# x and the final scale loaded during the expert loop; the last stage's sums by turns on VectorE and TensorE

### What does this kernel compute?

```python
h = rmsnorm(x, norm_ffn)
# each token: one of 4 groups, then 2 of its 8 experts, with gates g0, g1
yb = (silu(xe @ w_gate[e]) * (xe @ w_up[e])) @ w_down[e]   # per expert
x = x + g0 * yb0 + g1 * yb1
y = x * rsqrt(mean(x * x) + eps) * norm_final
```

### Which lines change?

`matrix1` stays allocated, and the tiles of the last stage are laid out in the two matrix buffers. After its last weight load, SyncE waits for the last pass of the groups to be done and then issues the nine loads of x and that of the scale. In `combine`, the odd tiles are summed by TensorE, into PSUM: x times the identity, plus each of the two halves of y times a diagonal matrix of gates that VectorE makes at the start. VectorE sums the even tiles as before. The normalized tile is written over x instead of over y.

```diff
+                sp.wait_ge(down_done, STRIPPED)
+                t["final"].load_x(sp, t)
...
+class FinalTiles:
+    def __init__(self, nc, matrix):
+        low, high = (m[:, :, :].rearrange("p j n -> p (j n)") for m in matrix)
...
+        self.x = [rows(high, i * D_MODEL) for i in range(TILES)]
+        self.g_final = rows(high, TILES * D_MODEL)
+        after_x = (TILES + 1) * D_MODEL
+        in_high = (STRIPS * WEIGHT_COLS - after_x) // both
+        self.y = [pair(high, after_x + i * both) for i in range(in_high)] + [pair(low, i * both) for i in range(TILES - in_high)]
...
+    def load_x(self, sp, t):
+        for i in range(TILES):
+            n = rows_of(i)
+            sp.dma_start(self.x[i][0:n, :], t["x_mid"][i * P:i * P + n, :]).then_inc(self.x_in[i], 16)
+        sp.dma_start(self.g_final, row_broadcast(t["norm_final"])).then_inc(self.gain_in, 16)
...
+        bank = [ctx.enter_context(nc.psum_tensor(f"com_bank{n}", [P, D_MODEL], F32)) for n in range(BANKS)]
+        def on_tensor(i):
+            return i % 2 == 1
+        def sum_of(i):
+            return bank[i // 2] if on_tensor(i) else x[i]
...
+                for i in range(1, TILES, 2):
+                    for c in range(TOP_K):
+                        last = v_.tensor_scalar(gate_on[:, 2 * i + c, :], ident[:, :], t["gates"][:, 2 * i + c:2 * i + c + 1], None, ALU.mult)
+                    last.then_inc(spread, 1)
...
+                    v_.scalar_tensor_tensor(x[i][0:n, :], sum_of(i)[0:n, :], stat[0:n, s + 2:s + 3], g_final[0:n, :], ALU.mult, ALU.mult).then_inc(normed[i], 1)
+                dve.wait_ge(gain_in, 16)
                 add(0)
-                dve.wait_ge(gain_in, 16)
-                for i in range(1, TILES):
-                    add(i)
-                    norm(i - 1)
+                for i in range(TILES - 1):
+                    if not on_tensor(i + 1):
+                        add(i + 1)
+                    norm(i)
                 norm(TILES - 1)
+            @block.tensor
+            def _(pe):
+                for i in range(1, TILES, 2):
+                    out = bank[i // 2]
+                    pe.wait_ge(spread, i // 2 + 1)
+                    pe.wait_ge(x_in[i], 16)
+                    pe.wait_ge(y_in[i], 16)
+                    for at in HALVES:
+                        mm(out[:, at], ident[:, :], x[i][:, at], start=True, stop=False)
+                        for c in range(TOP_K):
+                            last = mm(out[:, at], gate_on[:, 2 * i + c, :], y[i][:, c, at], start=False, stop=(c == TOP_K - 1))
+                    last.then_inc(summed[i], 1)
...
-                act.dma_start(x[0][:, :], t["x_mid"][0:P, :]).then_inc(x_in[0], 16)
-                act.dma_start(g_final[:, :], row_broadcast(t["norm_final"])).then_inc(gain_in, 16)
-                for i in range(1, TILES):
-                    n = rows_of(i)
-                    act.dma_start(x[i][0:n, :], t["x_mid"][i * P:i * P + n, :]).then_inc(x_in[i], 16)
...
+                    nc.scalar.activation(squares[0:n, :], sum_of(i)[0:n, :], ACT.Square, accum_out=stat[0:n, s:s + 1]).then_inc(squared, 1)
...
+            if phase is experts:
+                t["expert"].matrix.append(late_ctx.enter_context(nc.sbuf_tensor("ex_matrix1", [P, STRIPS, WEIGHT_COLS], F32)))
+                t["final"] = FinalTiles(nc, t["expert"].matrix)
...
-            if phase is experts:
-                late_ctx.close()
```

More of the change, by code:

```diff
@@ L1887, in experts @@
         w = t["expert"]
-        w.matrix.append(sb("matrix1", [P, STRIPS, WEIGHT_COLS]))
         m = t["mix"]
@@ L2259, in _, with rows_of, rows, pair @@
                     v_.tensor_copy(y[0][:, HALF_D:D_MODEL], up_bank[0][:, :]).then_inc(y_hi, 1)
+def rows_of(i):
+    return min(P, N_TOKENS - i * P)
+class FinalTiles:
+    def __init__(self, nc, matrix):
+        low, high = (m[:, :, :].rearrange("p j n -> p (j n)") for m in matrix)
+        both = TOP_K * D_MODEL
+        def rows(flat, first):
+            return flat[:, first:first + D_MODEL]
+        def pair(flat, first):
+            return flat[:, first:first + both].rearrange("p (c d) -> p c d", c=TOP_K)
+        self.x = [rows(high, i * D_MODEL) for i in range(TILES)]
[3 more added lines that the diff above has]
+        self.y = [pair(high, after_x + i * both) for i in range(in_high)] + [pair(low, i * both) for i in range(TILES - in_high)]
+        first = (TILES - in_high) * both
+        self.squares = rows(low, first)
+        by_gate = TILES * TOP_K * P
+        self.gate_on = low[:, first + D_MODEL:first + D_MODEL + by_gate].rearrange("p (i n) -> p i n", n=P)
+        self.gain_in, self.x_in = nc.alloc_semaphore("com_gain_in"), [nc.alloc_semaphore(f"com_x_in{i}") for i in range(TILES)]
+    def load_x(self, sp, t):
[3 more added lines that the diff above has]
+        sp.dma_start(self.g_final, row_broadcast(t["norm_final"])).then_inc(self.gain_in, 16)
 def combine(nc, t, ident):
@@ L2269, in sem @@
             return phase_semaphore(nc, t["phase_sems"], f"com_{name}")
[L2271 to L2275, removed]
+        f = t["final"]
+        x, y, g_final, squares, gate_on, gain_in, x_in = f.x, f.y, f.g_final, f.squares, f.gate_on, f.gain_in, f.x_in
+        eps, stat = sb("eps", [P, 1]), sb("stat", [P, 3 * TILES])
+        HALVES = (slice(0, 512), slice(512, D_MODEL))
+        BANKS = 4
+        bank = [ctx.enter_context(nc.psum_tensor(f"com_bank{n}", [P, D_MODEL], F32)) for n in range(BANKS)]
+        y_in = [sem(f"y_in{i}") for i in range(TILES)]
+        eps_set, spread, added, inverted = sem("eps_set"), sem("spread"), sem("added"), sem("inverted")
+        summed, squared, rooted = [sem(f"summed{i}") for i in range(TILES)], sem("squared"), sem("rooted")
         normed, tails_in, stored = [sem(f"normed{i}") for i in range(TILES)], sem("tails_in"), sem("stored")
-        def rows_of(i):
-            return min(P, N_TOKENS - i * P)
+        def on_tensor(i):
+            return i % 2 == 1
+        def sum_of(i):
+            return bank[i // 2] if on_tensor(i) else x[i]
         with nc.Block() as block:
@@ L2288, in _ @@
                 new = slice(WINDOW - DEC_SEQ, WINDOW)
-                for out_name, rows in (("sw_k_new", "swk_all"), ("sw_v_new", "swv_all")):
-                    sp.dma_start(t[out_name][:, new, :], t[rows][SEQ:N_TOKENS, :].rearrange("(b t) f -> b t f", t=DEC_SEQ)).then_inc(tails_in, 16)
+                for out_name, source in (("sw_k_new", "swk_all"), ("sw_v_new", "swv_all")):
+                    sp.dma_start(t[out_name][:, new, :], t[source][SEQ:N_TOKENS, :].rearrange("(b t) f -> b t f", t=DEC_SEQ)).then_inc(tails_in, 16)
                 for i in range(TILES):
@@ L2293, in _ @@
                     sp.wait_ge(normed[i], 1)
-                    sp.dma_start(t["y_all"][i * P:i * P + n, :], y[i][0:n, 0, :]).then_inc(stored, 16)
+                    sp.dma_start(t["y_all"][i * P:i * P + n, :], x[i][0:n, :]).then_inc(stored, 16)
                 sp.wait_ge(tails_in, 32)
@@ L2308, in add @@
                     v_.scalar_tensor_tensor(x[i][0:n, :], y[i][0:n, 0, :], t["gates"][0:n, 2 * i:2 * i + 1], x[i][0:n, :], ALU.mult, ALU.add).then_inc(added, 1)
-                    dve.wait_ge(added, i + 1)
-                    v_.scalar_tensor_tensor(x[i][0:n, :], y[i][0:n, 1, :], t["gates"][0:n, 2 * i + 1:2 * i + 2], x[i][0:n, :], ALU.mult, ALU.add).then_inc(summed, 1)
+                    dve.wait_ge(added, i // 2 + 1)
+                    v_.scalar_tensor_tensor(x[i][0:n, :], y[i][0:n, 1, :], t["gates"][0:n, 2 * i + 1:2 * i + 2], x[i][0:n, :], ALU.mult, ALU.add).then_inc(summed[i], 1)
                 def norm(i):
@@ L2316, in norm @@
                     dve.wait_ge(inverted, i + 1)
-                    v_.scalar_tensor_tensor(y[i][0:n, 0, :], x[i][0:n, :], stat[0:n, s + 2:s + 3], g_final[0:n, :], ALU.mult, ALU.mult).then_inc(normed[i], 1)
+                    v_.scalar_tensor_tensor(x[i][0:n, :], sum_of(i)[0:n, :], stat[0:n, s + 2:s + 3], g_final[0:n, :], ALU.mult, ALU.mult).then_inc(normed[i], 1)
+                dve.wait_ge(gain_in, 16)
                 add(0)
-                dve.wait_ge(gain_in, 16)
-                for i in range(1, TILES):
-                    add(i)
-                    norm(i - 1)
+                for i in range(TILES - 1):
+                    if not on_tensor(i + 1):
+                        add(i + 1)
+                    norm(i)
                 norm(TILES - 1)
+            @block.tensor
+            def _(pe):
+                mm = nc.tensor.matmul
+                for i in range(1, TILES, 2):
[8 more added lines that the diff above has]
+                    last.then_inc(summed[i], 1)
             @block.scalar
             def _(act):
-                act.dma_start(x[0][:, :], t["x_mid"][0:P, :]).then_inc(x_in[0], 16)
-                act.dma_start(g_final[:, :], row_broadcast(t["norm_final"])).then_inc(gain_in, 16)
-                for i in range(1, TILES):
-                    n = rows_of(i)
```

(5 more changed lines are left out.)

### What did one profiled run look like?

One profiled execution on the slowest core, in us unless ns is written; L12 is line 12 of the kernel. 1 busy time (PEld: TensorE's weight loads), 2 busy tenths in 40 slices (PEclk: granted clock), 3 DMA queues, 4 the chain that ended last, 5 costly groups with the idle time before them and its releaser, 6 DMA issues. The chain is left out here.

```text
span 1888.7 us, 28626 instructions
## 1 busy us (share of the span) xinstructions
PE 1564.9 (83%) x11257; PEld 772.2 (41%) x11257; DVE 555.7 (29%) x1686; ACT 419.4 (22%) x893; POOL 236.0 (12%) x289
## 2 busy tenths in 40 slices
PE   7689999899988788787466699849999999998850
PEld 3345444455544365555333355533333332332220
DVE  1122222266666412333222255540010010010007
ACT  1012111155555412222111133301100100100003
POOL 2000100000000076764000000000100110110000
PEclk9889999999999969999678799959999999999985
DMA  9968998721322099996599633219999999999939
GB/s 311 322 223 294 301 309 291 177 62 51 112 90 73 24 337 335 350 350 247 207 412 413 263 107 116 95 37 410 405 413 418 400 398 415 407 398 421 409 133 355
DMA packets 136678, 514.14 MB, mean 272 GB/s; under 512 B 24681, under 2 KB 65321, under 8 KB 106153
## 3 DMA queue, kind: packets, MB, share of 16 engines
q1 hardware_dynamic: 110376, 340.36, 47.8%
q0 software_dynamic: 23664, 167.00, 24.8%
q10 hardware_dynamic: 2528, 5.24, 0.8%
HBM read 463.44 MB, written 116.23 MB: 307 GB/s over the span
## 5 line engine op out<-in xcount | busy, mean ns | idle before, releaser
L421 PE MATMUL a_bank<-a_w_in,a_x_t 128*128 128x512 f32 (+1 forms) x576 | 232.7, 565 | 6.6 <-DVE a_x_t L352 5.9
L864 POOL DMA_INDIRECT lat_turned_pages<-cache_blocks,lat_block_index x128 | 121.3, 947 | 396.2 <-DVE lat_row_index L1026 357.6
L2055 PE MATMUL ex_up_bank<-ex_matrix,ex_x_t 128*32 128x512 f32 x1376 | 159.0, 606 | 12.5 <-DMA ex_matrix<-w_up 12.5
L421 PEld LDWEIGHTS a_bank<-a_w_in,a_x_t 128*128 128x128 f32 x576 | 110.1, 192 | 124.1 <-issue 100.8
L2055 PE MATMUL ex_gate_bank<-ex_matrix,ex_x_t 128*32 128x512 f32 x1376 | 152.9, 593 | 0.1
L1563 PE MATMUL mix_bank<-mix_w_out,mix_o_t 128*128 128x512 f32 x288 | 130.9, 614 | 1.5 <-ACT mix_o_t L1636 0.8
L672 ACT ACTIVATE b_scores<-b_scores,b_low 128x256 f32<-128x256 f32 (+7 forms) x128 | 99.1, 774 | 112.6 <-DVE b_low L718 111.8
L925 PE MATMUL lat_sum_bank<-lat_rows,lat_probs_t 128*64 128x128 f32 x1024 | 69.5, 285 | 37.2 <-DVE lat_probs_t L1053 34.4
L624 PE MATMUL b_turn<-ident,b_scores 128*128 128x128 f32 x576 | 86.5, 280 | 15.5 <-ACT b_probs_t L681 10.9
L2055 PEld LDWEIGHTS ex_up_bank<-ex_matrix,ex_x_t 128*32 128x32 f32 x1376 | 44.9, 112 | 120.3 <-issue 103.2
L2080 PE MATMUL ex_gate_bank<-ex_matrix,ex_hidden_t 128*32 128x512 f32 x688 | 92.1, 595 | 1.9 <-DVE ex_hidden_t L2219 0.8
(11 more groups left out here) (371 smaller groups left out, 1859.5 us busy)
## 6 DMA issues: line engine op xcount, KB each, us to landing
ex_matrix<-w_gate SPq DMA_DIRECT2D x62, 1024.0 KB, 11.0
ex_matrix<-w_up SPq DMA_DIRECT2D x62, 1024.0 KB, 11.7
ex_matrix<-w_down SPq DMA_DIRECT2D x62, 1024.0 KB, 12.5
sw_v_new<-state_sw_v POOLq DMA_DIRECT2D x32, 1020.0 KB, 16.9
sw_k_new<-state_sw_k POOLq DMA_DIRECT2D x32, 1020.0 KB, 19.8
win_k_t<-window_k_t SPq DMA_DIRECT2D x8, 2560.0 KB, 16.2
win_v<-window_v SPq DMA_DIRECT2D x8, 2560.0 KB
com_y<-expert_rows SPq DMA_DIRECT2D x8, 1024.0 KB, 23.8
```

Of the source, the lines that this page charges most:

```text
L421: last = mm(proj[n][:, 0:width], x_t[:, k, :], w_in[:, k, c0:c0 + width], start=(k == 0), stop=(k == KC - 1))
L864: gp.indirect_dma_start(out=turned_pages[s][b][:, d, :, :].rearrange("p a n -> p (a n)"), out_offset=None, in_=t["cache_blocks"], in_offse ...
L2055: last = mm(banks[p][strip(j), :], x_t[p][:, k, strip(j)], chunk(m, j, k, 0), start=(k == 0), stop=(k == KC - 1))
```

### How fast was the old version?

| what | value |
|---|---|
| median of three runs | 1892.95 us |
| the profiled execution's own time | 1890.46 us |
| its span | 1888.7 us |
| PE busy | 1564.9 us (83%) |
| VectorE busy | 555.7 us (29%) |
| ScalarE busy | 419.4 us (22%) |
| mean traffic | 272 GB/s |

### Faster or slower?

New time over old: 0.9916, so faster.

The kernel now takes 1878.56 us (median of 7 runs, 1877.11 to 1880.49) against 1893.39 us before (7 runs): a ratio of 0.9916 in the estimate over all runs, interval 0.9895 to 0.9937 (the two medians alone give 0.9922). The forecast was 1878.5 us.

The account below looks back on a forecast made before the run. VectorE was taken to bound the last stage: 1840.5 + 2.6 + 3 + 1.5 + 4 x 5.7 gives about 1870.4, plus 4.1 for the last store, a 1874.5 us span. Taking 14 to 15 us off the median gives 1878.5 us, range 1873 to 1885.

Parts of the forecast that it names:

- Moving the loads into an empty stretch gives y the queues alone: Start of the last stage: y tiles of 1 MB take some 2.5 us, first sum at about 1840.5 instead of 1842.72.
- VectorE sets the end: Last stage: VectorE needs about 5.7 us for two tiles with gaps, instead of 7.8, from additions and two norm passes.
- A steady pace from the second even tile on: Last stage after the first tile's bare wait for ScalarE: the remaining tiles cost 4 x 5.7 us on VectorE.
- Six matmuls a tile: TensorE's sums of four tiles: 0.45 us per 128x512 matmul, about 5.3 us for six at half clock, just under VectorE's time.
- The bytes left need about 33 us and stay just inside: Last stage's transfers: 13.5 MB left from 1837 take about 33 us, just within the forecast time.
- The strongest way to a loss: Late block and last stage: loads delay last gather and scatter about 10 us, sums trail 8 more, 1897 us; slower: 0.03.

### Why was the prediction right, and which step of it was not?

The kernel got 14.5 us faster in its last stage (from the issue of the first load of y to the end of the span) because x and the scale no longer share the DMA engines with y, and because, once y comes at the full rate, four of the nine sums can leave VectorE. With the early loads alone the stage took 45.0 us instead of 53.9, as VectorE's first sum came 2.9 us earlier and its waits for y behind it, 6.0 us, were gone; the whole kernel took 0.9942 of the time before (0.9915 to 0.997). With the tensor sums alone it took 53.05 us, and the kernel 0.9995 (0.997 to 1.0019). With both it took 39.4 us. So the loads are worth 8.9 us, the sums 5.6 us on top of them, and the sums without them 0.9 us: the sums pay only once y comes at the full rate. These shares are from one profiled execution of each kernel; the intervals of the whole times, 0.9895 to 0.9937 for both and 0.9915 to 0.997 for the loads alone, overlap.

- **Moving the loads into an empty stretch gives y the queues alone; first sum about 5.7 us into the stage.** Right: it came at 5.0 us instead of 7.9. The forecast named this one wait of VectorE for y; before the change there were five, 13.9 us in all, and with the loads moved only this one was left. y's first two tiles then came 2.55 us apart, where y's tiles came 5.0 us apart with x under way on the second queue. The Trainium skill, page "DMA: Bandwidth & Descriptors", section "Queues, rings and completion order", says that each DMA engine takes turns between the queue rows that have work, packet by packet. The trace agrees: two queues of loads halved the rate of the one that was waited for.
- **VectorE sets the end, at about 5.7 us for two tiles.** Right in the mechanism: 5.54 us, of which VectorE was busy for 5.28, and the chain of waits shows VectorE's additions, ScalarE's squares and root and the norm in a ring.
- **A steady pace from the second even tile on, 4 x 5.7 us.** Mis-sized for the first pair, which took 6.76 us (1847.79 to 1854.55): the first tensor sum ran 6.8 us, ScalarE squares the tiles in order, and VectorE stood for 1.37 us.
- **Six matmuls a tile, 0.45 us each at the full clock, 5.3 us at half.** This step failed. The row of 16 MATMULs in 7.13 us that it read was eight matmuls, since an f32 matmul appears there as two instructions; a 128x512 one costs 0.86 us at a granted clock of 1.00 (5.15 / 6), not 0.45. And the clock did not stay at half: it rose from 0.50 to 1.00 within the first sum, after TensorE had begun to work. That the two errors cancelled is luck: 5.3 stood where 5.15 was measured from the second sum on. Six matmuls at half the clock, by an estimate twice 5.15, would have been the 10.3 us that sums computed twice over showed, and that kernel took 59.5 us for the stage, 5.6 more than before the change: read rightly but with the clock left at half, the forecast would have been a loss. The Trainium skill, page "FP8 and Floating Point Precision", section "TensorE Precision Notes", says that true FP32 takes four passes through the array. An estimate from it, 4 x 512 columns at 2.4 GHz (the level of a granted clock of 1.00), is 0.85 us a matmul, and the trace agrees with 0.86.
- **The bytes left need about 33 us and stay just inside.** Right: in the changed kernel TensorE waited for y ahead of its first sum only. But there was little to spare: in the one execution with TensorE kept busy ahead of its first sum, that sum fell to 5.2 us, the stage stayed at 39.4 us, and TensorE waited 1.44 us for the last odd tile's y instead.
- **The strongest way to a loss: the moved loads hold up the late block (the last block of experts, beside which they run) by 10 us and the sums trail.** It didn't come. The last scatter was issued 25.10 us behind the late block's first matmul in both traces, and the stage began 8.10 and 8.09 us behind it.

### What carries over to other kernels?

Look for loads whose data are ready early and for a stretch in which the DMA engines idle: moving them lets the loads that are waited for come at the full rate, here y every 2.55 us instead of every 5.0, and 8.9 us less for the stage. Splitting an engine's work is worth what the arrival of its data allows, here 0.9 us before the loads were moved and 5.6 us after. Before pricing a matmul from a row, count its instructions against the matmuls in the source (16 for eight here), and take the clock from rows in which the engine has work: here it was 0.50 while TensorE idled and 1.00 from the second sum on.

### What did the runs show of the hardware?

An f32 matmul with 512 columns took 0.86 us at a granted clock of 1.00, in two MATMUL instructions of 0.43 us. When TensorE began its sums after some 17 us without work, the granted clock was 0.50 (the 1.2 GHz level); it was 0.60 in the mean of 1843.4 to 1847.0 and 1.00 (the 2.4 GHz level) from there, and this first sum took 6.8 us instead of 5.15. With six matmuls run ahead of it, the clock was 1.00 throughout and the sum took 5.2 us. Five megabytes of loads behind the last weights left the matmuls beside them as they were (16 instructions in 7.13 us before and after) and made GpSimd's wait for a scatter 0.6 us longer, 7.11 us instead of 6.52.
